# A decoder layer's FFN weights: the first gate and up projections in eight transfers during the attention, the first down projection in two after it

### Which function is being tuned?

```python
def swiglu(hn, w_gate_up, w_down):
    gu = hn @ w_gate_up
    g, u = jnp.split(gu, 2, axis=-1)
    return (jax.nn.silu(g) * u) @ w_down

def reference(x, mem, ...):
    h = x
    mn = rmsnorm(mem, mem_norm_g)
    ...                                   # h = h + mix(rmsnorm(h)) @ w_out
    h = h + cross_attention(rmsnorm(h, norm_xa_g), mn, xa_wq, xa_wkv, xa_wo)
    h = h + swiglu(rmsnorm(h, norm_ffn_g), ffn_w_gate_up, ffn_w_down)
    return rmsnorm(h, final_norm_g)
```

### What was edited?

The gate and up projections of the first group are loaded in eight transfers of two row blocks each instead of four of four, after tiles 1 to 8 of the attention instead of 1 to 4. The down projection, before in three transfers after tiles 5, 6 and 7, is loaded in two (three chunks, then two) after the transposed weights of tile 15 have landed. The waits of TensorE follow the new counts.

```diff
 def load_first_group(pool, k):
     G = FFN_GROUPS[0][1]
     wgu = k.wgu_d.rearrange("(k p) n -> p k n", p=128)
-    for g in range(7):
+    for g in range(8):
         weights_landed(pool, k, g + 1)
-        if g < 4:
-            dst, sem, at = ((k.wg[0], k.ld_wg[0], 0), (k.wu[0], k.ld_wu[0], HID))[g // 2]
-            half = slice(4 * (g % 2), 4 * (g % 2) + 4)
-            pool.dma_start(out=dst[:, half, 0:G * 128], in_=wgu[:, half, at:at + G * 128]).then_inc(sem, 16)
-        else:
-            lo, hi = 2 * (g - 4), min(2 * (g - 4) + 2, G)
-            pool.dma_start(out=k.wd[0][:, lo:hi, :],
-                           in_=k.wd_d[lo * 128:hi * 128, :].rearrange("(g p) n -> p g n", p=128)).then_inc(k.ld_wd[0], 16)
+        dst, sem, at = ((k.wg[0], k.ld_wg[0], 0), (k.wu[0], k.ld_wu[0], HID))[g // 4]
+        pair = slice(2 * (g % 4), 2 * (g % 4) + 2)
+        pool.dma_start(out=dst[:, pair, 0:G * 128], in_=wgu[:, pair, at:at + G * 128]).then_inc(sem, 16)
+    weights_landed(pool, k, NSUB - 1)
+    for lo, hi in ((0, 3), (3, G)):
+        pool.dma_start(out=k.wd[0][:, lo:hi, :],
+                       in_=k.wd_d[lo * 128:hi * 128, :].rearrange("(g p) n -> p g n", p=128)).then_inc(k.ld_wd[0], 16)
...
-            pe.wait_ge(k.ld_wg[0], 32)
-            pe.wait_ge(k.ld_wu[0], 32)
+            pe.wait_ge(k.ld_wg[0], 64)
+            pe.wait_ge(k.ld_wu[0], 64)
...
-            pe.wait_ge(k.ld_wd[gi], 16 if gi else 48)
+            pe.wait_ge(k.ld_wd[gi], 16 if gi else 32)
```

### What does the profiler show before the change?

The page is one execution under the profiler, slowest core; times in us unless marked ns, Lnnn a source line. Parts: engine busy times, 40 slices in busy tenths (PEclk is TensorE's granted clock), DMA queues, the critical chain, the costliest instruction groups (busy, mean ns, idle before and its releaser), DMA issues.

```text
span 858.8 us, 12508 instructions; the slowest of 8 cores (844.9 to 858.8 us)
## 1 busy us (share of the span) xinstructions
PE 801.3 (93%) x4119; PEld 383.5 (45%) x4192; DVE 440.6 (51%) x675; ACT 292.7 (34%) x575; POOL 86.7 (10%) x100
## 2 busy tenths in 40 slices
PE   1869889999999979999999999999999999999996
PEld 1424464444466434444444444444444444444443
DVE  2487476788746746676633323333233333325447
ACT  3482166567863534443111111111111111134444
POOL 6004232462000010000100001000010000000000
PEclk9998879999999989999999999999999999999999
DMA  9999933009792797454790008500085000002114
GB/s 193 287 214 156 211 62 66 1 2 194 135 168 44 130 158 126 79 111 78 116 162 1 1 1 122 99 1 1 1 123 99 1 0 1 1 1 98 50 73 172
DMA packets 86303, 75.98 MB, mean 88 GB/s; under 512 B 60928, under 2 KB 69376, under 8 KB 86112
## 3 DMA queue, kind: packets, MB, share of 16 engines
q0 software_dynamic: 21440, 42.11, 28.1%
q1 hardware_dynamic: 64800, 33.06, 17.9%
HBM read 82.01 MB, written 8.39 MB: 105 GB/s over the span
## 4 chain that ended last, share of the span: by engine, by line
PE 83%; DMA 8%; issue 3%; DVE 3%; ACT 2%; SPq 1%; POOL 1%; DVEq 0%; ACTq 0%; POOLq 0%
PE psA L601 40%; PE psB L601 39%; DMA sb_w_glu<-w_in 2%; DMA sb_hnT<-sb_hs 2%; DMA sb_h<-x 1%; DMA sb_win<-sb_aTT 1%; SPq L375 1%; PE psA L837 1%; PE psB L837 1%; ACT sb_junk L959 1%; PE psA L734 0%; PE psB L734 0%; PE psA L864 0%; DVE sb_ytmp L1421 0%; PE psB L864 0%
## 5 line engine op out<-in xcount | busy, mean ns | idle before, releaser
L1504 DVE TENSOR_TENSOR sb_h<-psB,sb_h 128x512 f32<-128x512 f32 x111 | 75.8, 690 | 63.9 <-PE psB L601 63.9
L959 ACT ACTIVATE sb_junk<-sb_h 128x1024 bf16<-128x1024 f32 x63 | 66.5, 1055 | 73.1 <-DVE sb_h L1504 53.6
L1637 DVE TENSOR_TENSOR sb_hmid<-psA,sb_sg 128x512 bf16<-128x512 f32 x45 | 31.1, 691 | 116.0 <-PE psA L601 106.3
L1207 ACT ACTIVATE sb_sg<-psB 128x512 f32<-128x512 f32 x44 | 26.3, 597 | 174.0 <-PE psB L601 168.8
L601 PE MATMUL psB<-sb_wd,sb_hmid 128*128 128x512 bf16 x353 | 85.0, 379 | 0.3
L601 PE MATMUL psA<-sb_hnT,sb_wu 128*128 128x512 bf16 x354 | 84.4, 379 | 0.4
L1207 ACT ACTIVATE sb_sg<-psA 128x512 f32<-128x512 f32 x44 | 26.2, 597 | 170.3 <-PE psA L601 170.3
L601 PE MATMUL psA<-sb_hnT,sb_wg 128*128 128x512 bf16 x346 | 82.3, 379 | 1.5 <-DMA sb_hnT<-sb_hs 1.1
L601 PE MATMUL psA<-sb_wd,sb_hmid 128*128 128x512 bf16 x339 | 82.3, 379 | 1.4 <-DVE sb_hmid L1637 1.1
L1637 DVE TENSOR_TENSOR sb_hmid<-psB,sb_sg 128x512 bf16<-128x512 f32 x43 | 29.7, 691 | 104.4 <-PE psB L601 101.2
L601 PE MATMUL psB<-sb_hnT,sb_wg 128*128 128x512 bf16 x344 | 82.4, 379 | 0.4
(11 more groups left out here) (192 smaller groups left out, 945.1 us busy)
## 6 DMA issues: line engine op xcount, KB each, us to landing
out<-sb_yb SPq DMA_DIRECT2D x15, 512.0 KB, 2.6
sb_h<-x SPq DMA_DIRECT2D x8, 512.0 KB, 12.8
sb_h<-x POOLq DMA_DIRECT2D x8, 512.0 KB, 37.1
sb_wg<-ffn_w_gate_up POOLq DMA_DIRECT2D x2, 1536.0 KB, 14.4
sb_wu<-ffn_w_gate_up POOLq DMA_DIRECT2D x2, 1536.0 KB, 22.1
sb_wd<-ffn_w_down POOLq DMA_DIRECT2D x2, 1536.0 KB, 28.7
sb_w_glu<-w_in POOLq DMA_DIRECT2D x4, 512.0 KB, 23.1
sb_w_uv<-w_in POOLq DMA_DIRECT2D x2, 1024.0 KB, 10.5
```

What stands on the lines that cost most here:

```text
L959: i = act.activation(out=junk[:], in_=k.h[:, g, :], func=AF.Square, accum_out=k.stat_t[:, si, g:g + 1])
L1207: act.activation(out=k.sgb[m % 2][:], in_=b.f32(), func=AF.Silu).then_inc(b.out, 1)
L1504: i = dve.tensor_tensor(out=k.h[:, g, hf * 512:(hf + 1) * 512], in0=b.f32(), in1=k.h[:, g, hf * 512:(hf + 1) * 512], op=ALU.add)
L1637: dve.tensor_tensor(out=k.hmid[i % 2][:, c, :], in0=b.f32(), in1=k.sgb[m % 2][:], op=ALU.mult).then_inc(b.out, 1)
```

### How long did it take before?

| | us |
|---|---|
| median of three runs | 858.88 (858.26 to 888.13) |
| the profiled execution, its own time | 859.84 |
| its span (core 0, the slowest) | 858.8 |
| spans of cores 0 to 7 | 858.8, 848.1, 845.3, 849.0, 857.0, 844.9, 855.9, 853.2 |
| PE busy in core 0 | 801.3 (93%) |
| DVE busy | 440.6 (51%) |
| ACT busy | 292.7 (34%) |
| POOL busy | 86.7 (10%) |

### What happened to the run time?

About level: a run takes 0.39% less time than it did.

| | before | after |
|---|---|---|
| median, us (20 runs each) | 859.49 | 855.48 |
| ratio after / before, comparable executions | | 0.9961, 95% interval 0.9948 to 0.9974 |
| the profiled execution, its own time | 859.84 | 853.77 |
| its span, slowest core | 858.8 (core 0) | 852.7 (core 5) |
| span of core 0 | 858.8 | 851.5 |

The change makes the kernel faster by 0.39%, about 3.4 us (2.2 to 4.5 by the interval).

The account below looks back on a forecast made before the run. TensorE was taken to bound the attention, running without gaps but for one. From 858.9 us, 7.4 us came off for core 0's collision and 1.5 us was added for late transposes: 853.0 us, range 848.5 to 859.0.

Parts of the forecast that it names:

- The stall at 313.94 us: TensorE in core 0's attention stands 4.58 us for a transposed row tile, then slow matmuls; predicted cost about 7.4 us.
- the number forecast for it: Core 0 was predicted to end near 851.5 us once its stall in the attention goes.
- Halving each part: Gate and up parts in the attention land in about 4.5 us, inside a 6.9 us tile, so the stall goes.
- cores 4 and 6 to the same transpose as core 0: In the attention, cores 4 and 6 stood 3.9 and 2.5 us for that transpose; predicted to fall to about 851 to 852 us.
- The down projection behind the attention costs 1.5 us: After the attention, its load from about 392.5 us overlaps transposes of rows 4 and on; 1.5 us put on that.
- row 8, which the forecast had waiting: FFN scaling on VectorE at 404.77 us, only once row 4 is transposed; margin under 1 us, hidden products queue behind.

### Why was the prediction right in direction and range, and too large in size?

The main cause is this. The weight transfers of the attention were asked for faster than they landed beside the transposes. 640 KB took 8.9 us, one attention tile takes 6.9 us, and a transfer was released by a transpose that the transfers in flight could delay (10.1 us instead of 3.3 ahead of the fourth in core 0). So they were issued in pairs under 3 us apart, a row transpose caught between the two of a pair took 12.6 to 14.7 us on four of eight cores instead of 3.3, and TensorE stood there 2.5 to 4.6 us and lost clock after it. With 320 KB per tile the transfers landed in 4.6 to 5.1 us at the median in core 0 and the row transposes within 6.5 us on every core. The stretch below, the attention with the first FFN chunks up to the first matmul of the down projection, took 127.2 to 127.4 us on all eight cores, where it had taken 128.1 to 134.8 (mean 131.2).

- *The stall at 313.94 us is the parts' piling up, and costs core 0 4.6 us of waiting and 2.8 us of clock, 7.4 in all.* Right: the stretch of core 0 fell by 7.5 us, from 134.8 to 127.3, and its span from 858.8 to 851.5 us, the number forecast for it. That the span agrees to the tenth is luck, since core 0 happened to enter the stretch at 278.9 us after 278.8 before.
- *Halving each part removes it.* Right in effect, and half right as a reason: how much is asked for per tile counts, and not only the size of one part. With the down projection behind the attention in each case, transfers of 320 KB issued two per tile brought stalls of 3.6 us back on two cores (mean 129.6 us), while 640 KB issued every second tile left none (mean 127.7 us) and no row transpose over 8.5 us. Each is one execution.
- *The whole stall was laid to gate and up, and cores 4 and 6 to the same transpose as core 0.* Incomplete. The down projection's first transfer followed the fourth of gate and up by 1.9 us in core 0, a second pair. On core 6 and on core 7, whose 4.31 us the forecast did not name, the late transpose was issued inside that second pair, at 313.19 and 307.89 us, and took 12.6 and 14.4 us. With the down projection alone moved away, behind the attention or to tiles 9 to 11, the means were 128.75 and 128.4 us against 131.2 and 131.0 in two profiles of the kernel before, and one core of sixteen had a stall (5.0 us) instead of seven. So in these profiles the move alone brings about 2.5 of the 3.8 us, though one core can still set the end. The gate and up split with the down projection inside the attention, after tiles 9 to 11, brings all 3.8 (127.3 us).
- *The down projection behind the attention costs 1.5 us through VectorE's wait for late transposes.* Wrong: it costs nothing. Its two transfers landed 7.7 and 9.8 us after their issues, in core 0 by about 396 us, and row 8, which the forecast had waiting, was scaled without idle time before it. The first gate matmul to the first down matmul took 21.94 us, and 21.93 before.
- *The sum, 858.9 - 7.4 + 1.5 = 853 us.* 855.48 us was measured, inside the range, but the gain is 3.4 us of the 5.9 forecast, and the 1.5 us that did not come hid part of the miss: without it the forecast would have been 851.5 us. The mis-sized term is the 7.4 us: one core's loss in one execution was taken for the gain of a median execution. The cores enter the stretch at times that the change does not touch, 270.0 to 278.8 us in the profile before and 272.8 to 280.2 after, and end some 445 us behind it. The slowest core is the one for which start and stretch together come last. In the profile before, core 0 was among the last to start and among the most stalled; in the profile after, the slowest is core 5, which started last (280.2 us) and lost nothing. In 19 of the 20 executions with the change, the longest span less 445.3 and 127.3 us puts the last start at 281.7 us in the median, an estimate: the profile before was one with early starts, whose late cores were the stalled ones. The mean loss per core, 131.2 - 127.3 = 3.9 us, is near the 3.4 measured, but that it sets the gain is not shown. The sixteen losses of two profiles, put at random on those starts, would delay the slowest core by some 5 us, an estimate. So why the median execution gained no more than 3.4 us is open in part, and so is what spreads the starts.

The Trainium skill, page "DMA: Bandwidth & Descriptors", section "Queues, rings and completion order", says that a DMA engine goes round the queues that have work for it, one packet at a time. With packets of equal length a transpose beside one busy queue would by that take about twice its 3.3 us, an estimate of 6.6 us. The page of core 0 before shows that they are not equal (packets, MB, share of 16 engines; q0 is GpSimd's queue, q1 has the transposes):

```profile
q0 software_dynamic: 21440, 42.11, 28.1%
q1 hardware_dynamic: 64800, 33.06, 17.9%
```

Over the 858.8 us that is 0.18 us for a packet of q0 and 0.038 us for one of q1 on average, 4.7 times as much. By the same rule a transpose could then take up to 5.7 times as long, 19 us, an estimate. The 6.0 us of core 0 with the change and the 14.7 us before both lie below that, so they do not speak against the rule; that it is what held the transposes up is not shown here.

### What carries over to other kernels?

Where transfers are paced by an event that the transfers themselves delay, compare one transfer's landing with the interval between the events. Here 8.9 us against 6.9 us broke the pace and the issues came in pairs, which GpSimd's timeline shows at a glance. Spread the bytes over more intervals; smaller transfers alone are not enough, as two of half the size per interval still stalled two cores. And where the slowest of several cores sets the time, do not take the loss of the core that was slowest in one profile for the gain of the median execution. Here that loss was 7.4 us and the gain 3.4 us; the mean loss over the cores, 3.9 us, was the better guess in this one case.

### What did the runs show of the hardware?

A DMA transpose between on-chip tiles that lands in 3.3 us at the median took 12.6 to 14.7 us on the four stalled cores of the kernel before, when it was issued between two weight transfers of 1152 to 1280 KB in all, themselves issued under 3 us apart; on the four other cores the longest took 7.5 to 11.5 us. In core 0 of the kernel before, TensorE's granted clock averaged 0.56 from 312 to 319 us, after 4.58 us of idling that ended at 313.94 us. Waits of 2.52 and 2.70 us were each followed by sixteen matmuls that took 5.30 us instead of 3.62. GpSimd's queue took 27.4% to 29.2% of the DMA engines' time on the eight cores before, 28.4% to 30.0% when that kernel ran again, and 29.1% to 29.7% with twice as many gate and up transfers of half the size: the split cost no more than such runs differ.
